# One order of eight matmuls: all high-part products of a narrow half before all low-part products, in a float32 encoder layer

## What was changed

The pair of matmuls inside the loops over k and t is taken apart. First the four `w_hi` matmuls of a half are issued, over both k and both banks, then the four `w_lo` matmuls in the same order of k and t. Operands, shapes, banks, waits and the signal on the last matmul stay. The number of matmuls and of weight loads stays; a bank still gets its matmuls with `start` before those that add to it. Wide halves are untouched.

```
                 pe.wait_ge(lo_done, i * per + (c + 1))
                 for k in range(2):
                     for t, b in enumerate((b0, b1)):
-                        w = (c % 4, k, slice(P * t, P * t + P))
-                        pe.matmul(bank[b][:], w_hi[:, w[0], w[1], w[2]], src[:, k0 + k, :],
+                        pe.matmul(bank[b][:], w_hi[:, c % 4, k, P * t:P * t + P], src[:, k0 + k, :],
                                   start=start and k == 0, stop=False, skip_group_check=True)
-                        last = pe.matmul(bank[b][:, T:2 * T], w_lo[:, w[0], w[1], w[2]], src[:, k0 + k, 0:T],
+                for k in range(2):
+                    for t, b in enumerate((b0, b1)):
+                        last = pe.matmul(bank[b][:, T:2 * T], w_lo[:, c % 4, k, P * t:P * t + P], src[:, k0 + k, 0:T],
                                          start=False, stop=True, skip_group_check=True)
                 last.then_inc(half_used, 1)
```

## What the kernel has to compute

```
h = rmsnorm(x, norm_mix_pre)                # 256 x 2048
proj = h @ w_in                             # z, xBC, dt, q, k, v, q_idx, k_idx, w_idx, gate logits
y_ssm = ssd_mixer(...) @ w_ssm_out
y_attn = dsa_mixer(...) @ w_attn_out
merged = g_ssm * y_ssm + g_attn * y_attn
x = x + rmsnorm(merged @ w_mix_out, norm_mix_post)
h = rmsnorm(x, norm_ffn_pre)
x = x + rmsnorm(conv_ffn(h, w_up, conv_w, conv_b, w_down), norm_ffn_post)
```

## The kernel as it stood

| | |
|---|---|
| median of three runs | 1833.48 us |
| profiled execution | 1833.28 us |
| its span | 1831.6 us |
| PE (matmul) busy | 1805.5 us, 99% |
| PEld (weight load) busy | 1527.4 us, 83% |
| DVE busy | 1306.4 us, 71% |
| ACT busy | 1098.5 us, 60% |
| granted TensorE clock, mean | 0.997 |

### One profiled run, no edit

How to read it: one execution, slowest core, us unless ns; L and a number is a source line. 1 busy time by engine, 2 the same in 40 slices (tenths; PEclk the granted TensorE clock), 3 DMA queues, 4 the chain that set the end, 5 groups by cost and what they waited for, 6 DMA issues and landing times.

```text
span 1831.6 us, 34379 instructions
## 1 busy us (share of the span) xinstructions
PE 1805.5 (99%) x9519; PEld 1527.4 (83%) x9519; DVE 1306.4 (71%) x2436; ACT 1098.5 (60%) x2147; POOL 162.0 (9%) x230
## 2 busy tenths in 40 slices
PE   8999999999999999999999999999999999999997
PEld 7888888888888888888888888877888888888886
DVE  6766687897888788777755555555787787775554
ACT  6554566666666667666755455544766666665443
POOL 2000001110110110111100000001111111110000
PEclk9999999999999999999999999999999999999999
DMA  7656666665666665666666666666566666666664
GB/s 214 205 165 184 179 184 177 199 185 176 198 184 187 179 199 161 191 200 201 198 200 189 185 195 192 215 217 188 156 190 187 188 185 186 187 185 190 194 195 147
DMA packets 362388, 345.00 MB, mean 188 GB/s; under 512 B 29073, under 2 KB 291361, under 8 KB 361569
## 3 DMA queue, kind: packets, MB, share of 16 engines
q1 hardware_dynamic: 357024, 325.14, 59.8%
q0 software_dynamic: 5280, 19.23, 3.2%
q10 hardware_dynamic: 32, 0.01, 0.0%
HBM read 342.13 MB, written 2.16 MB: 188 GB/s over the span
## 4 chain that ended last, share of the span: by engine, by line
PE 91%; DVE 3%; issue 2%; ACT 2%; DMA 1%; DVEq 0%; ACTq 0%; SPq 0%
PE bank L1467 37%; PE bank L1454 33%; PE bank L1456 17%; PE bank L1474 3%; ACT w_hi L516 1%; DMA raw<-in_w_mix_out 1%; DVE cc L1080 1%; DVE w_lo L892 1%; PE bank L1591 0%; DVE xc L1091 0%; DMA x_rows<-in_x 0%; DVE upad L898 0%; DVE out_t L1442 0%; ACT cc L626 0%; DVE cs_rows L1122 0%
## 5 line engine op out<-in xcount | busy, mean ns | idle before, releaser
L892 DVE TENSOR_TENSOR w_lo<-raw,w_hi 128x512 fp32r<-128x512 f32 x1224 | 856.0, 707 | 477.1 <-ACT w_hi L516 469.6
L516 ACT ACTIVATE w_hi<-raw 128x512 fp32r<-128x512 f32 x1224 | 761.7, 629 | 513.7 <-PE bank L1467 274.7
L1454 PE MATMUL bank<-h_s,w_hi 128*128 128x512 f32 x1824 | 658.1, 403 | 0.4 <-DVE h_s L910 0.3
L1456 PE MATMUL bank<-h_s,w_lo 128*128 128x256 f32 x1824 | 511.9, 281 | 0.0
L1454 PEld LDWEIGHTS bank<-h_s,w_hi 128*128 128x128 f32 x1824 | 342.6, 188 | 85.5 <-issue 5.3
L1454 PE MATMUL bank<-o_s,w_hi 128*128 128x512 f32 x1024 | 362.6, 399 | 2.5 <-issue 0.9
L1456 PEld LDWEIGHTS bank<-h_s,w_lo 128*128 128x128 f32 x1824 | 344.8, 189 | 0.4
L1467 PE MATMUL bank<-w_hi,y_s 128*128 128x512 f32 x1024 | 316.9, 389 | 0.0
L1456 PE MATMUL bank<-o_s,w_lo 128*128 128x256 f32 x1024 | 287.3, 281 | 0.0
L1467 PE MATMUL bank<-w_hi,h_s 128*128 128x512 f32 x768 | 241.9, 394 | 2.7 <-DVE w_lo L892 2.7
L1454 PEld LDWEIGHTS bank<-o_s,w_hi 128*128 128x128 f32 x1024 | 192.4, 188 | 50.9 <-DVE o_s L1329 1.3
(11 more groups left out here) (217 smaller groups left out, 1243.1 us busy)
## 6 DMA issues: line engine op xcount, KB each, us to landing
raw<-in_w_in SPq DMA_DIRECT2D x576, 256.0 KB, 3.0
raw<-in_w_up SPq DMA_DIRECT2D x256, 256.0 KB, 3.2
raw<-in_w_ssm_out SPq DMA_DIRECT2D x128, 256.0 KB, 3.3
raw<-in_w_down SPq DMA_DIRECT2D x128, 256.0 KB, 3.5
raw<-in_w_attn_out SPq DMA_DIRECT2D x64, 256.0 KB, 3.3
raw<-in_w_mix_out SPq DMA_DIRECT2D x64, 256.0 KB, 3.5
cs_rows<-cs_dram POOLq DMA_DIRECT2D x16, 512.0 KB, 5.0
cs_rows<-cs_dram POOLq DMA_DIRECT2D x16, 256.0 KB, 6.2
```

Source lines behind the costliest of these rows:

```text
L516: act.activation(w_hi[:, c % 4, :, :], raw[:, slot, 2 * m:2 * m + 2, :], ACT.Copy).then_inc(hi_done, 1)
L892: dve.tensor_tensor(w_lo[:, c % 4, :, :], raw[:, (c // 2) % 4, 2 * (c % 2):2 * (c % 2) + 2, :], w_hi[:, c % 4, :, :].bitcast(F32), ALU.sub ...
L1454: pe.matmul(bank[b][:], w_hi[:, w[0], w[1], w[2]], src[:, k0 + k, :], start=start and k == 0, stop=False, skip_group_check=True)
L1456: last = pe.matmul(bank[b][:, T:2 * T], w_lo[:, w[0], w[1], w[2]], src[:, k0 + k, 0:T], start=False, stop=True, skip_group_check=True)
```

## Forecast, written ahead of the run

TensorE was taken to bound the kernel in its gapless narrow halves; with low parts near 0.123 us, a half takes 1.40 us, 16 ns less, times 712 is 11 us, giving 1822 us (range 1794 to 1850 us).

## Timing with the edit

The kernel needs nearly the same time, 0.31% less.

The changed kernel takes 1825.44 us in the median of 22 runs (1824.2 to 1829.17). The kernel before, run beside it, takes 1832.11 us in the median of 22 (1825.62 to 1836.52). The ratio is 0.9969, with a 95% interval of 0.9961 to 0.9977, and the medians differ by 6.7 us. The runs of the kernel before spread over 11 us, those of the changed kernel over 5 us. Part of the latter goes with the granted clock: the 17 runs of the changed kernel with a mean of 0.998 took 1824.2 to 1826.22 us, the five with 0.997 took 1827.09 to 1829.17 us.

The account below looks back on a forecast made before the run.

Parts of the forecast that it names:

- on the path: Narrow halves: TensorE issues matmuls without a gap, weight waits total a few microseconds, so the whole change affects kernel time.
- 227 ns for each high part: Narrow halves after the change: each high-part matmul was counted at 0.227 us, the wide-half pace, four in a half.
- 123 ns for each low part: Narrow halves after the change: likeliest time near 0.123 us per low part, between 0.113 and 0.126 us; 1.40 us a half.
- The claim that a high part behind a high part goes at 227 ns: Narrow halves after the change: three high-part matmuls in a half follow one of their kind and should take 0.227 us.
- The point of 1822 us: Whole kernel: central forecast of 1822 us, from 16 ns less a half, times 712, which is 11 us.
- a late start: Old narrow halves: high-part matmul starts 13 ns late, because 256 streaming columns are too short to cover its 188 ns load.
- The way to slower: Four low parts in a row expose more load: 135 ns each, 1.447 us a half, about 1856 us; slower's chance 0.28.

## Looking back

### Why the prediction was right in its direction and too large in its size

**What bounds the kernel.** The forecast put all of the change on the path, since TensorE issues the narrow halves without a gap. That held: the time fell by 6.7 us (1832.11 to 1825.44 us, ratio 0.9969). In the profiled pair 5.8 us of 7.8 us lie in the narrow halves. The other 2 us come from code that is the same in both: the kernel before waited 0.5 us longer for weights there, and then ran seven matmuls at a granted clock of 0.50, which cost it 1.5 us. With the same mean granted clock of 0.998 the difference stays: 1825.25 us in the median of 17 runs of the new order against 1831.26 us in the median of 15 of the old, taken at another time.

**The main cause.** A narrow half is four high parts (`w_hi` against 512 columns) and four low parts (`w_lo` against 256 columns). In the old order it took 1413 ns in most of the kernel, and in the new order 1403 ns; 10 ns a half over 712 halves is 7 us. Both are longer than 1387 ns, the quickest pace at which the old order ran in the same trace. That is four times the 227 ns of a 512-column matmul in the wide halves and 120 ns for each low part; low parts that follow each other in the new order take 118 to 120 ns. The excess hangs on the short matmuls. With the low parts widened to 512 columns, and the old order, banks and weights kept, every matmul gave way at 227 ns and the kernel took 2118.09 us (one run), against the 2117 us that this rate gives. Where high and low parts alternate, the stream falls into a cycle of three pairs that takes 1060 ns in place of 1040; where four follow four, into one of two halves that takes 2807 ns in place of 2773. The change swapped the first for the second. That these cycles set the time is measured; why they have the length that they have is not known.

**Why less came than 7 us in the profiled halves.** The old order also runs at 1387 ns in some stretches, 61 of the 496 halves that nothing interrupted, depending on how the stream starts again after a break (nine halves from 1307.83 to 1320.31 us took 12.48 us; with small extra matmuls set between the tiles two of 30 pieces did so). The new order mostly keeps that pace only for a half or two after a break. So it wins 10 ns a half against the one pace and loses 17 ns against the other. The two paces may also be part of why the runs of the old order spread over 11 us, but that isn't shown: no trace of a run at 1826 us was taken. Some 2 us of the spread are something else. Among 13 runs of the kernel before that were taken together, those with a mean granted clock of 0.998 took 1825.43 or 1831.8 to 1832.0 us, and those with 0.997 took 1827.0 to 1827.7 or 1833.1 to 1834.0 us. The clock goes with the smaller step, and leaves the one of 6 us open.

**The step that was mis-sized.** The forecast took 227 ns for each high part and 123 ns for each low part, 16 ns less a half, and so 11 us. Measured are 232 ns and 119 ns in the mean, 10 ns less a half. The claim that a high part behind a high part goes at 227 ns failed: those three took 235, 232 and 228 ns in the mean, and the one behind a low part 234 ns. The low parts did better than forecast. The point of 1822 us was 3.4 us too low. It was counted from 1833.48 us, the median of three runs, where the median of 22 is 1832.11 us; the gain was forecast as 11 us and measured as 6.7 us.

**The mechanism was only partly right.** The forecast read the 13 ns between 240 and 227 ns as a late start, because 256 columns are too few to cover the next weight load. To the nanosecond the high part took 237 ns in the mean of the slower pace, so the difference is 10 ns, and the low part 117 ns. When the low parts had 128 columns, they followed each other at 0.11 us, and the high part behind them took 283 ns in place of 227 ns. So a load behind a short matmul does make the next one late, as the forecast had it, once the short one is below about 113 ns. The Trainium skill, page "TensorE: Matmul & The Clock Gate", section "LDWEIGHTS (loading the stationary operand)", puts a load at its column count over 1.2, an estimate of 107 ns for 128 columns; the trace with 128 columns is near it, with 110 to 113 ns between the starts of such matmuls. The recorded 188 ns for a load is longer than the distance at which loads can follow each other. But 113 ns is under the 120 ns of a 256-column matmul, and the old order does run at 1387 ns with every load in place. So an exposed load isn't a fixed cost behind each short matmul. The count of places where a short one gives way to a long one doesn't set the pace either: with one such place a half took 1403 ns; with two (two high, two low) 1393 ns, and the kernel 1821.59 us against 1831.5 us; with four 1387 or 1413 ns.

**Banks are out.** With the low part always behind the high part of another bank the kernel took 1832.11 us against 1831.5 us, no gain. With the four high parts sorted by bank it took 1826.73 us, the time of the changed kernel.

**The way to slower did not come.** The forecast's rival had four short matmuls in a row exposing more of their loads, 135 ns each. They took 119 ns on average. That fits a load that needs about 113 ns and is covered with a few nanoseconds to spare.

**What stays open.** Why a mixed stream settles into a cycle that is 7 to 27 ns a half longer than its parts, and why one break brings the quick pace and another not. Whether a stream of 256-column matmuls alone would be free of it isn't known either. The small slack of a load under a short matmul (about 7 ns of 120) makes it likely that load and matmul stream get in each other's way, but no run here separates this from another resource that both use.

### What to carry to other kernels

Where long and short matmuls alternate in a stream bound by TensorE, measure the distance between starts over tens of repetitions, and compare it with the sum of what each size takes alone, or with the quickest pace in the same trace; a loss of up to 2% can sit there with no idle time in any view. Try several groupings and not only the two ends: two and two (1393 ns) beat both one and one (1413 ns) and four and four (1403 ns). A pattern whose pace depends on how it starts may also make the time of a kernel vary from run to run, and runs with a slightly lower mean granted clock took about 2 us more here, so a small difference needs many runs or a long unbroken stretch of trace.

### What the runs showed that was not expected

- The same 16 matmuls took 2.77 us in one place and 2.83 us in another of one execution, at a granted clock of 1.00 in both, and each pace held until other matmuls were issued in between. In the kernel before, the quick pace also ended at a wait of 0.82 us with nothing issued.
- A matmul of 512 columns takes 227 ns beside the 213 ns that 512 columns at 2.4 GHz make, and one of 256 columns, by what is left of the quick pace, 120 ns beside 107: about 13 ns each time. The Trainium skill, page "TensorE: Matmul & The Clock Gate", section "Back-to-back issue gap", gives the column count over 2.4 and 2.5 ns more for the isolated gap, an estimate of 216 ns for 512. The wide halves here, a stream with a weight load for every matmul, don't go that fast: 227 ns, 11 ns more.
- Four matmuls of 128 columns in the same stream, with the delay of the high part behind them, took 0.46 us, 0.115 us each. So cutting the low parts from 256 to 128 columns, which removes 712 x 4 x 53 ns = 151 us of streaming, saved only about 20 us against the changed kernel (1805.87 us in one run against 1825.44 us).
